# Hybrid decoder layer on one Trainium2 core: the output projection ends with token tile 0 ahead of tile 1, and the router works per tile

### What does this kernel compute?

```python
def cross_attention(hq, memn, w_q, w_kv, w_o):
    ...
    o = jnp.einsum('bhqk,bkhd->bqhd', p, v).reshape(B_, S_, D_MODEL)
    return o @ w_o

def moe(xn, w_router, b_router, w_gate_up, b_gate_up, w_down, b_down):
    logits = (xn @ w_router + b_router).astype(jnp.float32)
    top_val, top_idx = lax.top_k(logits, TOP_K)
    gates = jax.nn.softmax(top_val, axis=-1)
    ...
    def expert_block(args):
        tok, e = args
        xb = xn[tok]
        hact = clamped_swiglu(xb @ w_gate_up[e] + b_gate_up[e])
        return hact @ w_down[e] + b_down[e]
    ...

x = x + cross_attention(rms_norm(x, norm_xattn), memn, w_q, w_kv, w_o)
xn = rms_norm(x, norm_moe).reshape(B_ * S_, D_)
x = x + moe(xn, w_router, b_router, w_gate_up, b_gate_up, w_down, b_down)
```

### Which lines change?

The projection's last two chunks are taken in another order: tile 0 through chunks 2 and 3, then tile 1 through chunk 2, the turning of tile 0's rows, then tile 1 through chunk 3. The units of this stage have PSUM banks of their own. Tile 0's logits are made by four partial sums and a fold as before, tile 1's by eight accumulating matmuls, and the choice runs for each tile by itself. The matmuls that keep TensorE busy meanwhile are four ahead of the ranks and four behind them, where nine stood behind them. VectorE computes the number of rounds ahead of the low part of tile 1. The first gather accumulates all blocks of the high part, then of the middle part, then of the low part, where it took the three parts of each block together, and its scaling by the gain leaves the loop.

```diff
-REST_BANK = (2, 6)
+REST_BANK = (0, 2)
-                        ("pT", 4, ["act", "dve"]), ("oT", 4, ["lo"]), ("o", 4, ["dve"]),
-                        ("xnT", 4, ["act", "act", "act", "dve"]), ("logitT", 1, ["act"]),
-                        ("logit", 1, ["dve"]), ("rank", 1, ["dve"])):
+                        ("pT", 4, ["act", "dve"]), ("oT", 4, ["lo"]), ("oa", 2, ["dve"]), ("xa", 2, ["act", "dve"]),
+                        ("ob", 2, ["dve"]), ("xb", 1, ["act"]), ("foldT", 1, ["act"]), ("xc", 1, ["dve"]),
+                        ("logita", 1, ["dve"]), ("logitb", 1, ["dve"]), ("rank", 1, ["dve"])):
+LAST_BANK = {"oa": 0, "ob": 2, "xa": 4, "xb": 6, "xc": 7, "foldT": 4, "logita": 5, "logitb": 6, "rank": 7}
+            elif name == "o":
+                used.append(("unit_done", UNIT["ob"] + 2))
...
-            added_up = lambda t: (S["freed_dve"], evacuated(UNIT["o"] + 2 * t + 1)[1])
+            added_up = lambda t: (S["freed_dve"], evacuated(UNIT["ob" if t else "oa"] + 1)[1])
+
+            def turned_rows(name, k, t):
+                act.wait_ge(S["unit_done"], UNIT[name] + 1)
+                nc.scalar.activation(xn_f[:, k:k + 4, t * P:(t + 1) * P],
+                                     ps[:, LAST_BANK[name], :].rearrange("p (k t) -> p k t", t=P), ACT.Copy)\
+                    .then_inc(S["freed_act"], 1)
             square(6, res[:, 0, :], xpart[2][:, 0, :], added_up(0))
             high_rows(0)
-            for j in range(3):
-                evacuate("xnT", j, lambda j, b: nc.scalar.activation(
-                    xn_f[:, 2 * j:2 * j + 2, :], two(b), ACT.Copy).then_inc(S["freed_act"], 1))
+            turned_rows("xa", 0, 0)
             middle_rows(0)
-            evacuate("logitT", 0, lambda j, b: nc.scalar.activation(
-                logit_t, b[:, 0:T], ACT.Copy).then_inc(S["freed_act"], 1))
+            turned_rows("xb", 0, 1)
+            act.wait_ge(S["unit_done"], UNIT["foldT"] + 1)
+            nc.scalar.activation(logit_t[:, 0:P], ps[:, LAST_BANK["foldT"], 0:P], ACT.Copy).then_inc(S["freed_act"], 1)
             square(7, res[:, 1, :], xpart[2][:, 1, :], added_up(1))
             high_rows(1)
             middle_rows(1)
...
-                for u in ((UNIT["o"] + 3,), (UNIT["xnT"] + 2, UNIT["xnT"] + 3))[t]:
-                    eng, count = evacuated(u)
-                    dve.wait_ge(freed[eng], count)
+                dve.wait_ge(S["freed_dve"], evacuated(UNIT["ob" if t else "oa"] + 1)[1])
                 V.scalar_tensor_tensor(rest_rows[t], res[:, t, :], rstd[:, 6 + t:7 + t], xpart[0][:, t, :],
                                        ALU.mult, ALU.subtract).then_inc(S["part_rest"], 1)
-            for j in range(3):
-                evacuate("o", j, onto_residual)
+            def residual_added(name, t):
+                for h in range(2):
+                    dve.wait_ge(S["unit_done"], UNIT[name] + h + 1)
+                    part = res[:, t, h * BANK:(h + 1) * BANK]
+                    V.tensor_tensor(part, part, ps[:, LAST_BANK[name] + h, :], ALU.add).then_inc(S["freed_dve"], 1)
+
+            def turned_rows(name, i, t):
+                dve.wait_ge(S["unit_done"], UNIT[name] + i + 1)
+                V.tensor_copy(xn_f[:, 4:8, t * P:(t + 1) * P],
+                              ps[:, LAST_BANK[name] + i, :].rearrange("p (k t) -> p k t", t=P))\
+                    .then_inc(S["freed_dve"], 1)
+
+            def chosen(t, name):
+
+                dve.wait_ge(S["unit_done"], UNIT[name] + 1)
+                V.scalar_tensor_tensor(logit[:, t, 0:EXPERTS], ps[:, LAST_BANK[name], 0:EXPERTS],
+                                       rstd[:, 6 + t:7 + t], router_b, ALU.mult, ALU.add)\
+                    .then_inc(S["freed_dve"], 1)
+                dve.wait_ge(S["freed_dve"], evacuated(UNIT[name])[1])
+                link(V.max(top8[:, 8 * t:8 * t + 8], logit[:, t, 0:EXPERTS]))
+                V.tensor_scalar(negtop[:, t:t + 1], top8[:, 8 * t:8 * t + 1], -1.0, None, ALU.mult)\
+                    .then_inc(S["gate_in"], 1)
+                link(V.memset(top8[:, 8 * t + TOPK:8 * t + 8], ABSENT))
+                link(V.match_replace(without[:, t, :], top8[:, 8 * t:8 * t + 8], logit[:, t, :], 2 * ABSENT / 3))
+                V.tensor_tensor(pick16[:, t, :], without[:, t, 0:EXPERTS], logit[:, t, 0:EXPERTS], ALU.not_equal)\
+                    .then_inc(S["picked"], 1)
+
+            residual_added("oa", 0)
             inverse_root(0)
-            evacuate("o", 3, onto_residual)
+            turned_rows("xa", 1, 0)
             rest_rows_of(0)
-            evacuate("xnT", 3, copied(xn_f))
             low_rows(0)
+            residual_added("ob", 1)
+            turned_rows("xc", 0, 1)
+            dve.wait_ge(S["in_router"], 64)
+            dve.wait_ge(S["rstd_done"], 1)
+            chosen(0, "logita")
             inverse_root(1)
-
...
+            chosen(1, "logitb")
             rest_rows_of(1)
...
-            dve.wait_ge(S["picked"], 1)
+            dve.wait_ge(S["picked"], TT)
+            got = ps[:, LAST_BANK["rank"], 0:3 * EXPERTS].rearrange("p (t e) -> p t e", e=EXPERTS)
...
             select(0, 0)
-            low_rows(1)
             V.tensor_reduce(cntmax, got[:, TT, :], AX.X, ALU.max).then_inc(S["freed_dve"], 1)
             dve.wait_ge(S["freed_dve"], evacuated(u)[1])
             link(V.tensor_scalar(nround, cntmax, float(SLOTS), 1.0, ALU.is_gt, ALU.add))
@@ -1059,6 +1076,7 @@
                 link(V.scalar_tensor_tensor(nround, cntmax, float(SLOTS * n), nround, ALU.is_gt, ALU.add))
             link(V.tensor_copy(nround_i[:], nround))
             dve.sem_inc(S["route_done"], 1)
+            low_rows(1)
 
...
+            x_whole(0, 0)
             n = needed_rounds(dve)
             with dve.Fori(0, n) as r:
-                x_whole(r, 0)
                 select(r, 1)
                 with dve.If(r < 1):
...
+                    dve.wait_ge(S["out_done"], (r + 1) * BLOCKS + 1)
+                    x_whole(r + 1, 0)
...
-            token_major("o", "attn")
-            transposed("xnT", res, lambda t: (S["freed_dve"], evacuated(UNIT["o"] + 2 * t + 1)[1]))
+            def cleared(unit):
+                eng, count = evacuated(unit)
+                pe.wait_ge(freed[eng], count)
+
+            def projected(j, t):
+
+                hi, lo = act_hi["attn"], act_lo["attn"]
+                w_hi, w_lo = (w.rearrange("p (k n) -> p k n", n=D) for w in parts("o", j))
+                tiles_ready("attn", 2 * j + 1)
+                mine = slice(t * P, (t + 1) * P)
+                for kk in range(2):
+                    k = 2 * j + kk
+                    for h in range(2):
+                        b, cut = ps[:, LAST_BANK["ob" if t else "oa"] + h, :], slice(h * BANK, (h + 1) * BANK)
+                        nc.tensor.matmul(b, hi[:, k, mine], w_hi[:, kk, cut], start=k == 0, stop=False)
+                        nc.tensor.matmul(b, hi[:, k, mine], w_lo[:, kk, cut], start=False, stop=False)
+                        last = nc.tensor.matmul(b, lo[:, k, mine], w_hi[:, kk, cut], start=False, stop=k == KT - 1)
+                        if k == KT - 1:
+                            last.then_inc(S["unit_done"], 1)
+                return last
+
+            def rows_turned(bank, t, half):
+
+                for k in range(4 * half, 4 * half + 4):
+                    last = nc.tensor.transpose(ps[:, bank, (k % 4) * P:(k % 4 + 1) * P], res[:, t, k * P:(k + 1) * P],
+                                               ident)
+                last.then_inc(S["unit_done"], 1)
+
+            def keep_warm(n):
+                for _ in range(n):
+                    nc.tensor.matmul(ps[:, 0, :], xpart[0][:, 0, 0:P], xpart[0][:, 0, 0:BANK], start=True, stop=True)
+
+            for i in range(4):
+                cleared(UNIT["pT"] + i)
+            for j in range(2):
+                projected(j, 0)
+                projected(j, 1).then_inc(S["chunk_used"], 1)
+            projected(2, 0)
+            projected(3, 0)
+            projected(2, 1).then_inc(S["chunk_used"], 1)
+            for half in range(2):
+                cleared(UNIT["oT"] + half)
+                cleared(UNIT["oa"] + half)
+                rows_turned(LAST_BANK["xa"] + half, 0, half)
+            projected(3, 1)
+            cleared(UNIT["oT"] + 2)
+            cleared(UNIT["ob"])
+            rows_turned(LAST_BANK["xb"], 1, 0)
 
             pe.wait_ge(S["in_rest"], 16)
             pe.wait_ge(S["router_scaled"], 1)
-            b = begin(UNIT["logitT"])
+            cleared(UNIT["xa"])
+            cleared(UNIT["xa"] + 1)
+            b = ps[:, LAST_BANK["foldT"], :]
             for kk in range(2):
...
+                    last = nc.tensor.matmul(b[g * EXPERTS:(g + 1) * EXPERTS, 0:P], router_w[:, k, :], xn_f[:, k, 0:P],
                                             start=kk == 0, stop=kk == 1)
             last.then_inc(S["unit_done"], 1)
-            eng, count = evacuated(UNIT["logitT"])
```

(93 more changed lines are left out.)

### What does the profiler show before the change?

One profiled execution on the slowest core, in us unless ns is written; L12 is line 12 of the kernel. 1 busy time (PEld: TensorE's weight loads), 2 busy tenths in 40 slices (PEclk: granted clock), 3 DMA queues, 4 the chain that ended last, 5 costly groups with the idle time before them and its releaser, 6 DMA issues.

```text
span 1253.4 us, 18114 instructions
## 1 busy us (share of the span) xinstructions
PE 1182.1 (94%) x7504; PEld 611.6 (49%) x7504; DVE 478.9 (38%) x741; ACT 250.6 (20%) x353; POOL 5.6 (0%) x12
## 2 busy tenths in 40 slices
PE   8999999999899999999999989998999999989997
PEld 7999998998533333333333333333333333333332
DVE  6877767664422322222223222222222222222223
ACT  6348544544410100001000000000000000001002
POOL 0000100000000000000000000000000000000000
PEclk9999999999999999999999999999999999999999
DMA  8525747645899999999999999999999999999995
GB/s 327 200 101 203 265 149 275 250 145 216 354 385 429 428 427 433 433 430 432 432 431 431 434 431 432 433 430 433 431 433 432 430 433 434 432 424 428 428 427 228
DMA packets 27341, 461.49 MB, mean 368 GB/s; under 512 B 3216, under 2 KB 3360, under 8 KB 4512
## 3 DMA queue, kind: packets, MB, share of 16 engines
q1 hardware_dynamic: 26784, 460.16, 87.7%
q0 software_dynamic: 224, 0.54, 0.2%
q10 hardware_dynamic: 288, 0.12, 0.0%
HBM read 459.76 MB, written 1.05 MB: 368 GB/s over the span
## 4 chain that ended last, share of the span: by engine, by line
PE 61%; DMA 37%; DVE 1%; issue 0%; ACT 0%; SPq 0%; DVEq 0%; ACTq 0%
DMA late<-in_w_gate_up 36%; PE ps L1368 29%; PE ps L1233 5%; PE ps L1234 5%; PE ps L1235 5%; PE ps L1417 3%; PE ps L1254 2%; PE ps L1252 2%; PE ps L1253 2%; PE ps L1268 2%; PE ps L1391 1%; PE ps L1425 1%; DMA raw<-in_dense 1%; PE ps L1321 1%; PE ps L1301 1%; PE ps L1369 1%
## 5 line engine op out<-in xcount | busy, mean ns | idle before, releaser
L1368 PE MATMUL ps<-late,s 128*64 128x512 f32 x1224 | 556.4, 598 | 55.1 <-DMA late<-in_w_gate_up 54.1
L1369 PE MATMUL ps<-late,s 128*64 128x512 f32 x1224 | 556.4, 598 | 0.0
L1368 PEld LDWEIGHTS ps<-late,s 128*64 128x64 f32 x1224 | 155.7, 136 | 395.3 <-issue 303.4
L1117 DVE TENSOR_TENSOR res<-res,ps 128x1024 f32<-128x1024 f32 x64 | 78.1, 1221 | 246.6 <-PE ps L1417 239.2
L1233 PE MATMUL ps<-act_hi,whi 128*128 128x256 f32 x576 | 163.6, 284 | 1.6 <-ACT act_hi L533 1.0
L1235 PE MATMUL ps<-act_hi,wlo 128*128 128x256 f32 x576 | 163.0, 283 | 0.0
L1234 PE MATMUL ps<-act_lo,whi 128*128 128x256 f32 x576 | 163.0, 283 | 0.0
L1369 PEld LDWEIGHTS ps<-late,s 128*64 128x64 f32 x1224 | 155.7, 136 | 0.0
L689 ACT ACTIVATE early<-ps 128x512 f32<-128x512 f32 x64 | 34.7, 594 | 551.7 <-PE ps L1369 551.7
L792 DVE TENSOR_TENSOR wlo<-raw,whi 128x2048 fp32r<-128x2048 f32 x47 | 107.3, 2288 | 49.5 <-ACT whi L525 49.5
L1368 PE MATMUL ps<-raw,s 128*64 128x512 f32 x272 | 123.9, 598 | 0.0
(11 more groups left out here) (195 smaller groups left out, 877.6 us busy)
## 6 DMA issues: line engine op xcount, KB each, us to landing
late<-in_w_gate_up SPq DMA_DIRECT2D x44, 4096.0 KB, 20.9
late<-in_w_gate_up SPq DMA_DIRECT2D x31, 2048.0 KB, 15.6
raw<-in_dense SPq DMA_DIRECT2D x51, 1024.0 KB, 4.8
late<-in_w_down SPq DMA_DIRECT2D x11, 4096.0 KB, 20.6
raw<-in_w_down SPq DMA_DIRECT2D x11, 4096.0 KB, 20.6
late<-in_w_down SPq DMA_DIRECT2D x12, 2048.0 KB, 18.0
raw<-in_w_down SPq DMA_DIRECT2D x7, 2048.0 KB, 20.7
early<-in_w_gate_up SPq DMA_DIRECT2D x5, 2048.0 KB, 9.3
```

The source lines that it names most:

```text
L1117: V.tensor_tensor(res[:, t, :], res[:, t, :], ps[:, OUT_BANK[t]:OUT_BANK[t] + 2, :].rearrange("p b n -> p (b n)"), ALU.add)\
L1368: nc.tensor.matmul(ps[0:SLOTS, bank, :], x_tile, lower, start=start, stop=stop)
L1369: return nc.tensor.matmul(ps[SLOTS:P, bank, :], x_tile, upper, start=start, stop=stop)
```

### How long did it take before?

| | us |
|---|---|
| time, median of 3 runs | 1255.14 |
| lowest, highest | 1254.75, 1255.41 |
| span of the profiled execution | 1253.4 |
| TensorE busy in that span | 1182.1 (94%) |
| VectorE busy | 478.9 (38%) |
| ScalarE busy | 250.6 (20%) |

### What did the forecast say?

The prediction took the weight stream's pause, ended by expert 0's first matmuls, as the bound. Low part 1 later (+0.8 us) and a shorter gather with less issue (-1.5 us) gave -0.7 us: 1254.4 us, range 1251.8 to 1256.4.

### Faster or slower?

New time over old: 1.0015, so close to no change.

The changed kernel takes 1257.63 us (median of 15 runs; 1254.04 to 1258.82) where the kernel before takes 1255.16 us beside it (median of 15). The medians are 2.47 us apart; the ratio, estimated from all these runs, is 1.0015, with a 95% interval of 1.0009 to 1.0022. So the changed kernel is slower by about 0.15%. Its runs lie in two groups: four with a mean granted clock of 0.997 took 1254.04 to 1255.09 us, eleven with 0.993 to 0.996 took 1256.84 to 1258.82 us. (The granted clock is the share of TensorE's full clock that the profile records.) The profiled execution took 1256.95 us, its span is 1254.8 us (1253.4 before): one trace shows 1.4 us of the loss.

A forecast was written before the change was run, and what follows sets the result against it.

The forecast's parts named there:

- the sum: Whole kernel: +0.8 us for low part 1 moved back, -1.5 us at the gather, giving -0.7 us.
- strongest counter-case: TensorE idles awaiting tile 1's rows, the clock stays low into expert 0, first buffers free 3 us later: 1258 us.
- a loss of over 0.2%: Total time: the changed kernel slower than the kernel before by over 0.2%; chance 0.11.
- The size of the earlier start: Start of expert 0's matmuls, 340.19 us before: sooner by the net of +0.8 - 1.5 = -0.7 us.
- The low part of tile 1 moved back: VectorE ahead of the gather's end: low part 1 goes behind the round count, about 0.8 us later.
- the 16 matmuls left behind it: Gather behind low part 1: 16 instead of 48 matmuls, about 0.7 of 1.98 us stay, a gain of 1.3 us.
- the issue ahead of them: Issue at the gather's matmuls behind low part 1: a gain of 0.2 us.
- Tile 1 gains nothing: VectorE: tile 0's low part precedes tile 1's residual adds, which end near 329.3; tile 1's square stays at about 329.9 us.
- The choice of tile 1: Router, behind tile 1's square: root and choice within 0.3 us of before.
- The stream: Expert loop's weight stream: only its pause on full buffers counts, until expert 0's matmuls free one; nothing else touches it.
- two weight chunks would be loaded later without harm: Weight stream: the later release of two chunks does no harm if it still finds transfers queued.
- each microsecond of an earlier start would come off the total: Start of expert 0's matmuls: each microsecond sooner cuts the total by one, up to a pause of about 4 us.

### Why was the prediction wrong?

**The main cause.** The prediction said 1254.4 us, 0.7 us less than before; the changed kernel took 1257.63 us, slower by a ratio of 1.0015 (1.0009 to 1.0022). The cause is the granted clock of TensorE. The change leaves TensorE idle for 2.2 us while it waits for tile 1's residual rows, and for about 1 us twice more right ahead of expert 0. Behind such gaps the clock fell to the lower of its two levels (1.2 instead of 2.4 GHz). In the profiled execution that hit expert 0's first matmuls, which then stood 0.85 us apart instead of 0.43. They free the weight buffers, so the reloads came 1.24 us later than before, although expert 0 had begun 0.45 us sooner. Fillers, matmuls whose results nobody uses, settle it: with fillers in these three gaps and the order of the work unchanged, the traced clock stayed at 1.00 from 320 to 350 us and the time was that of the kernel before, a ratio of 1.0001 (0.9992 to 1.0010). The two ratios differ by 0.0014, more than the 0.0011 of uncertainty that their intervals give together.

**The step that failed: the clock was left out of the sum.** The sum had an earlier start of expert 0 and nothing for matmuls at the lower clock, 1.69 us in the changed kernel's trace. The prediction saw the clock at 0.50 in 337 to 338 us of the kernel before and named as its strongest counter-case that the clock would stay low into expert 0 and free the first buffers 3 us later, at 1258 us. It gave a loss of over 0.2% a chance of 0.11 and set the high end at 1256.4; the ratio of 1.0015 is still within 0.2%, the time is above that end. The counter-case had the right place and cause; its weight was wrong, and that its 1258 lies so near 1257.63 is partly luck. The old fall did not stretch on: the clock was at 1.00 from 335 to 340 us and fell anew at about 340.4. And the buffers came free 1.24 us later in the trace, not 3. The change moved the gaps, and the fall with them: in the kernel before, whose longest gap was 2.83 us, the fall lay ahead of expert 0 and cost next to nothing. With that gap filled the gather shrank from 1.98 to 1.56 us, and expert 0 began at the same point (26.91 against 26.94 us, measured from the same earlier weight load in both traces), since VectorE had to read the round count first.

**Either set of gaps was enough for a fall, and where it lands differs.** In the changed kernel's trace it came at 340.4 us, on the experts. With only the later gaps filled it came at about 328.6 us, at the end of the 2.22 us gap, on the turning of rows and the logits, and delayed expert 0 by 1.44 us. With only the 2.22 us gap taken away it came on expert 0's first matmuls again. With the split gather and the early round count taken back it came at about 334.4 us and held the whole gather at half speed, 2.72 us for 48 matmuls. The Trainium skill, on the page "TensorE: Matmul & The Clock Gate" (section "What's actually happening"), says that the monitor behind the gate runs free of the kernel, so that the point of transition varies between runs. These traces agree: with the same 2.22 us gap open, the granted clock in 329 to 330 us was 0.50 in one of them and 1.00 in two others.

**What stays open.** The medians of the two kernels are 2.47 us apart, and the trace's later reloads account for 1.24 us. A second fall at about 549 us, behind a wait of 2.77 us for weights, stands in the changed kernel's trace and not in that of the kernel before, and its cost could not be told apart from other shifts of 0.05 to 0.61 us there. An execution with both an early fall and one on expert 0 would lose about 3 us (an estimate, 1.44 + 1.69), but none was traced. The mean clock of a run does not say where its falls lay: with the later gaps filled, runs at 0.997 took from 1254.88 to 1256.15 us.

**The size of the earlier start: right way, too large.** The forecast was 0.7 us, the trace shows 0.45. The low part of tile 1 moved back by 0.96 us (0.8 forecast), the 16 matmuls left behind it took 0.64 us in place of 48 in 1.98 (a gain of 1.34, forecast 1.3), and the issue ahead of them saved 0.15 (0.2). Scaling and the wait behind it took 0.07 more. That the gain of 1.34 counted in full has a reason that the prediction did not give: the change also took the reading of the round count out of the way of the first scaling. The kernel before with a gather shortened by fillers alone gained nothing.

**Tile 1 gains nothing: right, and it was the larger matter.** The prediction said that VectorE's low part of tile 0, ahead of tile 1's residual adds, would hold tile 1 at its old time. The adds ended at 328.86 us (estimate 329.3), and the square began at 329.86, as estimated. The choice of tile 1 ended 0.45 us later than before (0.3 allowed). The same wait is TensorE's 2.2 us gap. With the adds put ahead of the low part that gap was 0.19 us, expert 0 began 2.04 us sooner than in the changed kernel, and the kernel took 1253.86 us, a ratio of 0.9989 (0.9980 to 0.9998) to the kernel before.

**The stream: right as long as the clock holds.** That two weight chunks would be loaded later without harm was right (the first of these loads at 322.59 instead of 319.86 us; the DMA share stayed at about 1.00 up to 340 us). That each microsecond of an earlier start would come off the total was not. From expert 0's first matmul to the reload of the buffer that expert 1's first gate-up matmuls had read it is 20.13 or 20.14 us in every trace without a fall on it, and 21.82 us in the two with one. So the start of expert 0 set the reloads only at a constant clock. Nor did a lead at the reloads last: that of 0.80 us with the adds put ahead was 0.21 us at about 594 us and 1.3 us from 1115 us on.

### What carries over to other kernels?

When a change moves small steps in front of a matmul stage, list TensorE's gaps before and after it, and not just the new start time: a fall of the clock that lay beside another wait can come to lie on the work that sets the end. Price it by rows at both levels (here 1.69 us for expert 0's first matmuls), and if one execution shows it, expect the runs to spread. To hold the clock, remove the gap at its source first (one swapped step on VectorE was worth 2.04 us of start), and fill what stays; the two together were not tried here.

### What did the runs show of the hardware?

In these traces short idle gaps of TensorE came ahead of a fall of the granted clock. With the gap of 2.22 us open it fell to 0.50 at its end in one trace (between 328 and 329 us) and not at all there in another (1.00 up to 340 us). In the latter, with gaps of 1.12 and 1.04 us behind it, it fell at about 340.4 us, when the engine had been busy again since 339.74. In the expert loop it fell at about 548.7 us, behind a wait of 2.77 us for weights. With fillers in the gaps ahead of expert 0, these stretches held 1.00.

The round count had a price that the busy rows don't show: where VectorE reads it ahead of its first scaling, that scaling began 1.33 us behind the end of the cast that makes the number in one trace and 1.37 us in another, although the gather had ended 0.42 us ahead of it in the first. That the reading takes this time is inferred from the two distances; no run changed it alone.
